# Eight late chunks of the adaptive modulation as unsplit fp32 products with stationary weights

## What was changed

Late slabs are no longer in the plan of splits. PE reads them unsplit from their ring of three buffers: eight fp32 products a slab, the 128 x 128 piece of weights stationary and the nine columns of the conditioning moving, and the result lies in bank 4 with channels on partitions. DVE adds the bias straight into mod and frees the bank. The copies of rows and the transposes are gone, the loads of late slabs follow those of their half tiles and wait for PE's use of the ring, and in the bn loop DVE's addition stands ahead of the tile's product.

```diff
         c, i = divmod(j, ADA_PARTS)
+        if c >= ADA_START:
+            if i == 0:
+                pl.use_pair(("ad", c), 2)
+            return
         pl.add_slab(("ad", c, "w", i), 2 * ADA_CHUNK)
         pl.step(("ad", c, "w", i), ("ad", c))
-        if i == 0 and c >= ADA_START:
-            pl.use_pair(("ad", c), 2)
-            pl.use_pair(("adt", c), 3)
...
+            load_to(pl.slab[("gr", NR - 1, "w", 0)])
+            for name in ("gb", "bn"):
+                for m in range(KD):
+                    for i, q in enumerate(later_slabs(name, m)):
+                        load_to(pl.slab[(name, m, "w", i)])
+                        n = q - START_SLABS
+                        if n >= ADA_RING:
+                            sp.wait_ge(late_used, n - ADA_RING + 1)
+                        sp.dma_start(ada_late[:, n % ADA_RING, :], w["w_ada"][q // ADA_PARTS, q % ADA_PARTS])\
+                            .then_inc(late_in[n % ADA_RING], 16)
...
+            def late_modulation(q):
+
+                c, i = divmod(q, ADA_PARTS)
+                n = q - START_SLABS
+                if i == 0:
+                    take_pair(("ad", c))
+                pe.wait_ge(late_in[n % ADA_RING], 16 * (n // ADA_RING + 1))
+                for kk in range(2):
+                    for t in range(ADA_CHUNK // P):
+                        at = kk * ADA_CHUNK + t * P
+                        mm = nc.tensor.matmul(ps[:, 4, t * NSEQ:(t + 1) * NSEQ], ada_late[:, n % ADA_RING, at:at + P],
+                                              csil[:, 2 * i + kk, :], start=i == 0 and kk == 0 and t == 0,
+                                              stop=i == ADA_PARTS - 1 and kk == 1, skip_group_check=True)
+                mm.then_inc(late_used, 1)
...
-            def turn_later(c):
-                pe.wait_ge(*pair_freed(("ad", c)))
-                dst, full = take_pair(("adt", c))
-                ada_turn(ada_row[:, c % 2, :], dst[:, 0, :], full)
...
-                project((name, m), parts, hi, lo, after=[lambda q=q: modulation(q) for q in later_slabs(name, m)],
-                        before_last=(lambda: turn_later(c)) if m % 2 == 0 and c >= ADA_START else None)
+                project((name, m), parts, hi, lo, after=[lambda q=q: modulation(q) for q in later_slabs(name, m)])
...
-            turn_later(ADA_CHUNKS - 1)
+            pe.wait_ge(*pair_freed(("ad", ADA_CHUNKS - 1)))
...
-            def modulation_rows(name, m):
-
-                c, i = divmod(later_slabs(name, m)[1], ADA_PARTS)
-                split_to(pl.slab[("ad", c, "w", i)] + AHEAD)
-                if i == ADA_PARTS - 1:
-                    act.wait_ge(multiplied, pl.tile_end[("ad", c)])
-                    if c >= ADA_START + 2:
-                        wait_pair(act, ("adt", c - 2))
-                    do(A(ada_row[:, c % 2, :], ps[0:2 * NSEQ, 4, :], ACT.Copy), *pair_freed(("ad", c)), wait=False)
...
             def ada_out(c):
-                wait_pair(dve, ("adt", c))
-                do(add_bias(c, 1, ps[:, 6, :]), *pair_freed(("adt", c)))
+                dve.wait_ge(late_used, ADA_PARTS * (c - ADA_START + 1))
+                t = ADA_CHUNK // P
+                bias = vcol("b_ada", t * c, t).unsqueeze(2).to_broadcast([P, t, NSEQ])
+                do(V.tensor_tensor(mod[:, t * c:t * (c + 1), :],
+                                   ps[:, 4, 0:t * NSEQ].rearrange("p (t c) -> p t c", c=NSEQ), bias, ALU.add),
+                   *pair_freed(("ad", c)))
...
                 if m and m % 2 == 0:
                     ada_out(ADA_START + m // 2 - 1)
-                c, i = divmod(later_slabs("gb", m)[1], ADA_PARTS)
-                split_to(pl.slab[("ad", c, "w", i)] + AHEAD)
             for m in range(KD):
                 ahead(("bn", m), 1)
+                if m % 2 == 0:
+                    ada_out(ADA_START + (KD + m) // 2 - 1)
                 wait_took(dve, ("gb", m))
                 wait_tile(dve, ("bn", m))
                 t, c = took(("bn", m))
                 do(V.tensor_tensor(halves(gbr[:, m, :]), halves(gbr[:, m, :]), out_tile(("bn", m)), ALU.mult), t, c,
                    wait=False)
-                if m % 2 == 0:
-                    ada_out(ADA_START + (KD + m) // 2 - 1)
-                c, i = divmod(later_slabs("bn", m)[1], ADA_PARTS)
-                split_to(pl.slab[("ad", c, "w", i)] + AHEAD)
             ada_out(ADA_CHUNKS - 1)
```

More of the change, by code:

```diff
@@ L364, in hybrid_layer_kernel @@
         rnn = ExitStack()
-        ada_row = sb(rnn, "ada_row", [2 * NSEQ, 2, ADA_CHUNK])
         ada_late = sb(rnn, "ada_late", [P, ADA_RING, COLS])
@@ L454, in hybrid_layer_kernel @@
         dve_step, act_step, pool_step = sem("dve_step"), sem("act_step"), sem("pool_step")
+        late_used = sem("late_used")
         row_ready, turned0, cond_ready = sem("row_ready"), sem("turned0"), sem("cond_ready")
@@ L548, in raw_slab @@
                         pl.kinds[kind][n - RAW] if n >= RAW else None)
[L549 to L553, removed]
+            return ada_raw[:, n, :], ada_in[n], 16, None
         def scores(j):
@@ L564, in rnn_memory_free @@
             eng.wait_ge(stored, 16)
-            wait_pair(eng, ("adt", ADA_CHUNKS - 1))
+            eng.wait_ge(late_used, ADA_PARTS * (ADA_CHUNKS - ADA_START))
         class Own:
@@ L604, in _ @@
             sp.dma_start(rg_w[:], w["w_rg"]).then_inc(rg_in, 16)
-            load_to(pl.slab[("bn", KD - 1, "w", 1)])
+            load_to(pl.slab[("gr", NR - 1, "w", 0)])
[8 more added lines that the diff above has]
+                            .then_inc(late_in[n % ADA_RING], 16)
             sp.wait_ge(last_saved, NR)
@@ L682, in modulation @@
                 c, i = divmod(q, ADA_PARTS)
-                if c >= ADA_START and i == 0:
-                    take_pair(("ad", c))
-                dst = ps[:, c if c < ADA_START else 4, :]
+                if c >= ADA_START:
+                    late_modulation(q)
+                    return
+                dst = ps[:, c, :]
                 s = pl.slab[("ad", c, "w", i)]
@@ L752, in _ @@
                 project(("gr", n), [KD], h_hi, h_lo)
-            def turn_later(c):
-                pe.wait_ge(*pair_freed(("ad", c)))
-                dst, full = take_pair(("adt", c))
-                ada_turn(ada_row[:, c % 2, :], dst[:, 0, :], full)
             recurrent_gates(NR - 1)
             def project_with_modulation(name, m, parts, hi, lo):
-                c = ADA_START + (m + (KD if name == "bn" else 0)) // 2 - 1
-                project((name, m), parts, hi, lo, after=[lambda q=q: modulation(q) for q in later_slabs(name, m)],
-                        before_last=(lambda: turn_later(c)) if m % 2 == 0 and c >= ADA_START else None)
+                project((name, m), parts, hi, lo, after=[lambda q=q: modulation(q) for q in later_slabs(name, m)])
             for m in range(KD):
@@ L1104, in _ @@
                 evacuate(("gb", m), gbr[:, m, :], ACT.Sigmoid, bias=vcol("b_gb", m))
-                modulation_rows("gb", m)
             for m in range(KD):
                 split_to(pl.slab[("bn", m, "w", 1)] + AHEAD)
-                modulation_rows("bn", m)
             def gn_squares(h):
```

## The program it belongs to

```python
mod = (jax.nn.silu(c) @ p['w_ada'] + p['b_ada'])[:, None, :]     # c: 9 x 1024, w_ada: 1024 x 6144
sh1, sc1, g1, sh2, sc2, g2 = jnp.split(mod, 6, axis=-1)
h = rmsnorm(x, p['norm_pre_mix']) * (1 + sc1) + sh1
...
gates = jax.nn.sigmoid((h @ p['w_mgate'] + p['b_mgate']).astype(f32))
ga, gb = jnp.split(gates, 2, axis=-1)
mixed = (ga * branch_ret + gb * branch_rnn) @ p['w_out']
x = x + g1 * rmsnorm(mixed, p['norm_post_mix'])
h2 = rmsnorm(x, p['norm_pre_ffn']) * (1 + sc2) + sh2
```

## The kernel as it stood

| | before |
|---|---|
| median of three runs | 1546.73 us (1546.11 to 1549.68) |
| profiled execution, span | 1542.5 us |
| PE busy over the span | 1422.0 us (92%) |
| DVE, ACT busy over the span | 859.4 us (56%), 568.5 us (37%) |
| 258 to 325 us: PE, DVE, ACT busy of 67.0 us; granted clock | 56.07, 51.44, 37.75; 0.95 |
| 325 to 436 us: PE, DVE, ACT busy of 111.0 us; granted clock | 110.23, 52.80, 41.60; 1.00 |
| PE's waits in 258 to 436 us | 7.4 (once) for xc, 3.5 (twice) for w_lo, 0.8 (once) for ada_row |

### Profiler output for the unedited kernel

One profiled execution on the slowest core, in us unless ns is written; L12 is line 12 of the kernel. 1 busy time (PEld: TensorE's weight loads), 2 busy tenths in 40 slices (PEclk: granted clock), 3 DMA queues, 4 the chain that ended last, 5 costly groups with the idle time before them and its releaser, 6 DMA issues.

```text
span 1542.5 us, 24001 instructions
## 1 busy us (share of the span) xinstructions
PE 1422.0 (92%) x10168; PEld 1311.7 (85%) x10168; DVE 859.4 (56%) x1022; ACT 568.5 (37%) x769; POOL 281.9 (18%) x352
## 2 busy tenths in 40 slices
PE   5798887899999999999999999999499999999994
PEld 2498777789999788889879988999399999999993
DVE  4699999844436367537635854773743333332224
ACT  5477666543333332323133232434332222212220
POOL 3364555100012313311320231000200000000002
PEclk9799998999999999999999999999699999999997
DMA  7122112465442524432541443223022222232321
GB/s 319 69 70 68 56 58 86 132 208 169 163 158 94 177 89 148 155 117 85 176 163 62 147 154 123 79 95 145 0 83 92 87 86 93 82 91 76 88 76 58
DMA packets 49499, 172.70 MB, mean 112 GB/s; under 512 B 5488, under 2 KB 5616, under 8 KB 49008
## 3 DMA queue, kind: packets, MB, share of 16 engines
q1 hardware_dynamic: 39024, 135.51, 26.9%
q0 software_dynamic: 9216, 33.56, 6.5%
q10 hardware_dynamic: 1152, 2.10, 0.4%
HBM read 149.82 MB, written 21.32 MB: 111 GB/s over the span
## 4 chain that ended last, share of the span: by engine, by line
PE 64%; DVE 6%; ACT 1%; issue 1%; ACTq 0%; DVEq 0%
PE ps L644 54%; PE ps L853 2%; PE ps L864 2%; PE ps L836 1%; PE ps L880 1%; PE ps L890 1%; PE ps L882 1%; DVE mo L1645 1%; DVE x_res L1646 1%; PE ps L711 1%; DVE s_lo L1458 0%; PE ps L793 0%; DVE rsn L1641 0%; PE ps L806 0%; DVE work L1523 0%
## 5 line engine op out<-in xcount | busy, mean ns | idle before, releaser
L644 PE MATMUL ps<-h_hi,w_hi 128*128 128x272 f32 x2240 | 475.8, 294 | 40.6 <-DVE w_lo L1276 22.3
L644 PE MATMUL ps<-h_hi,w_lo 128*128 128x272 f32 x2240 | 467.6, 291 | 0.0
L644 PE MATMUL ps<-h_lo,w_hi 128*128 128x272 f32 x2240 | 466.2, 290 | 0.0
L644 PEld LDWEIGHTS ps<-h_hi,w_hi 128*128 128x128 f32 x2240 | 359.2, 191 | 51.8 <-issue 39.6
L1276 DVE TENSOR_TENSOR w_lo<-raw,w_hi 128x1024 fp32r<-128x1024 f32 (+3 forms) x204 | 246.4, 1208 | 233.2 <-ACT w_hi L982 229.9
L644 PEld LDWEIGHTS ps<-h_lo,w_hi 128*128 128x128 f32 x2240 | 356.6, 191 | 0.0
L644 PEld LDWEIGHTS ps<-h_hi,w_lo 128*128 128x128 f32 x2240 | 354.0, 191 | 0.0
L982 ACT ACTIVATE w_hi<-raw 128x1024 fp32r<-128x1024 f32 (+3 forms) x204 | 203.0, 995 | 219.8 <-PE ps L644 178.1
L1811 POOL TENSOR_TENSOR mo<-mo,rsn 128x512 f32<-128x512 f32 x6 | 9.6, 1597 | 566.6 <-DVE rsn L1641 566.6
L1558 DVE SCALAR_TENSOR_TENSOR state<-state,ps 128x512 f32<-128x512 f32 x64 | 41.1, 684 | 111.3 <-PE ps L890 111.2
L644 PE MATMUL ps<-a_hi,w_hi 128*128 128x272 f32 x352 | 73.6, 291 | 2.1 <-DVE a_lo L1285 2.1
(11 more groups left out here) (228 smaller groups left out, 2010.5 us busy)
## 6 DMA issues: line engine op xcount, KB each, us to landing
raw<-in_w_head SPq DMA_DIRECT2D x48, 512.0 KB, 3.6
raw<-in_w_fin SPq DMA_DIRECT2D x44, 512.0 KB, 3.5
ada_late<-in_w_ada SPq DMA_DIRECT2D x32, 512.0 KB, 4.2
state<-in_state POOLq DMA_DIRECT2D x32, 512.0 KB, 4.2
out_rs<-state POOLq DMA_DIRECT2D x32, 512.0 KB, 3.5
raw<-in_w_rnn SPq DMA_DIRECT2D x24, 512.0 KB, 3.7
ada_raw<-in_w_ada SPq DMA_DIRECT2D x16, 512.0 KB, 14.4
raw<-in_w_bret SPq DMA_DIRECT2D x16, 512.0 KB, 3.5
```

The source lines that it names most:

```text
L644: mm = nc.tensor.matmul(dst[:, half, :], a, b[:, half * HALF:(half + 1) * HALF], start=first and j == 0, stop=last and j == 2)
```

## Measured

Run time went up by 4.3%.

The changed kernel takes 1614.12 us (median of four runs, 1612.72 to 1617.09) against 1548.02 us for the kernel before on the same chip: a ratio of 1.043, 95% interval 1.0417 to 1.0443, 66 us more. The forecast was 1563 us, 1553 to 1576; it had the side right and the size wrong by a factor of four.

What follows compares the result with a forecast made beforehand. PE was taken to bound the stretch from 258 to 436 us. Products plus 2, new waits and clock plus 21, turns minus 3.5 and split waits minus 3.5 gave net plus 16: 1563 us, range 1553 to 1576.

Steps and rivals of the forecast that it cites:

- PE bounds the stretch: From 258 to 436 us PE sets the pace, so the splits of 32 slabs leaving DVE and ACT are off the path.
- The products' pace: Late slabs on PE: 512 records at 0.06 us, 31 us, against 29 us before for 32 slabs: plus 2.
- The way to the other side: Late products on PE: 0.03 us a record saves 15 us, ending at 1547 us; chances: faster 0.09, within 0.3% 0.10.
- The new wait at the chunk start: PE waits for DVE's addition behind the next tile's splits: 2.2 us four times, about 1.7 twice, about 7 once.
- The clock: At the third gate tile, the long wait brings a lower clock, as in a stretch at 0.95: about 2 us more.
- the long wait: PE's wait at the third gate tile, where the last block's recurrence (5.4 us) stands between as well: about 7 us.
- The savings: In the late modulation, turns leave PE, minus 3.5 us, and PE's waits on split weights go, minus 3.5 us.

## Afterwards

### Why the prediction had the side right and the size wrong

The change made the kernel 66 us slower (1548.0 to 1614.1 us). The main causes are two, of about 29 and 45 us: unsplit fp32 products with 128 stationary columns, which go at the pace of their weight loads, and PE's seven waits (22.5 us) at the start of a chunk for DVE's addition of the chunk before, which cost as much again in clock. About 8 us that the change saves stand against them.

- **PE bounds the stretch, and the work taken from DVE and ACT is worth nothing by itself.** Right. DVE and ACT lost 39 and 34 us of busy time and nothing of it shows beyond PE's 3.5 us of waits for splits; with neighbouring chunks in two banks, so that the waits are gone, and one product of eight in each late slab the kernel took 1517.2 us, and the prices of PE's work and waits alone give 1548.4 - 29.1 + 7.2 - 8 = 1518.5.
- **The products' pace.** Wrong, the first large miss. The forecast took the transposes' 0.07 us from start to start as the nearest row, guessed 0.06 us a record and so 31 us against 29, plus 2. Measured are 0.113 us a record at full clock, 512 x 0.113 = 57.9 us against 32 x 0.91 = 29.1, plus 28.8. In a run that varied the shapes by chunk, 64 moving columns in place of nine left the 0.113 us as it was, 64 stationary columns in place of 128 gave 0.058, and 18 rows in place of 128 gave 0.112: the record is its weight load, and the load goes by stationary columns. The Trainium skill ("TensorE: Matmul & The Clock Gate", section "LDWEIGHTS (loading the stationary operand)") puts a load at columns / 1.2 ns whatever the number of rows, which as an estimate is 107 ns for 128 columns and 53 for 64; the run agrees within a tenth at full clock, with 113, 58 and, for 18 rows, 112 ns. At half clock, behind the 8.1 us wait, the loads stand 0.21 us apart. The transposes were no fit row: 18 rows alone do not make an ordinary product as quick.
- **The way to the other side, weight loads so well hidden that a record takes 0.03 us.** Did not come: with nine moving columns the load is not hidden, 0.113 us a record. The kernel's large products, with 272 moving columns, start 0.125 us apart.
- **The new wait at the chunk start.** Right in kind, place and number: PE waits at seven chunk starts for DVE's addition, which stands behind the splits, and moving the addition ahead of the splits, with nothing else changed, took all seven away (1568.4 us). The size was 22.5 us where 19 were forecast. One link was wrong: in the gate tiles the last split waits not for PE's half tile but for its slab's load, which SyncE now issues behind a load of a late slab that itself waits for PE; that made the two shorter of those waits 2.8 and 2.6 us in place of 1.7.
- **The clock.** Wrong, the second large miss. The forecast let only the long wait lower it, for 2 us. It fell to half (1.2 GHz) at every one of the seven waits and once more at the end. Taking away waits of 22.5 us, by neighbouring chunks in two banks, gave back 45.4 us (1568.8 us), so 22.9 us were clock; by the traces, outside the waits, 27.5 us of clock are missing with them and 2.1 without. With only one product of eight and the waits kept (1556.9 us), the clock still fell seven times, but 16 us of it were missing in all and not 31: the wait lowers it, the short products behind it keep it low, and run at half pace meanwhile.
- **The savings.** About right, as far as remainders show: forecast were 7 us for turns and split waits, and no run has them by themselves. What the other terms leave is 66.1 - 28.8 - 22.5 - 22.9 = -8.1 us; the run with two banks and one product of eight leaves 1517.2 - 1548.4 + 29.1 - 7.2 = -9.3 us.

Summed, the forecast had 2 + 19 + 2 - 7 = 16, the runs 28.8 + 22.5 + 22.9 - 8.1 = 66.1, the last term a remainder.

### What to carry to other kernels

Swapping the stationary and the moving operand is priced by stationary columns first: when few columns move (nine and 64 here), the weight load is the product, and an unsplit fp32 product pays it twice (2 x 0.113 us for 128 columns). Where an engine frees a buffer that PE waits for, that instruction belongs ahead of work that itself waits for PE or for a load; moving one addition up was worth 46 us here, as much as a second bank. And a wait on a busy PE can cost more than its length: seven waits of 2.1 to 8.1 us cost twice theirs here, as the clock fell with each, and 1.6 times (39.7 us for 24.2) with few short products behind them, while two of 1.7 and 1.8 us in the kernel before cost no clock.

### What was not expected of the hardware

- The load of fp32r weights takes as long as one of an unsplit product's two loads: 0.113 us for 128 columns. The kernel's large products, 0.125 us apart, are hardly slower than their loads.
- What PE did before the clock fell: in the kernel before, two waits of 1.7 and 1.8 us, between products that kept it busy, left the granted clock at 1.00 (PE busy 2.30 of 4 us from 304 to 308 us). In the kernel after, 24 of the 25 slabs of short products (1.85 us each) with no wait ahead of them brought no drop; but with 18 rows in place of 128, three of four slabs (1.86 us of weight loads) did, without a wait. In the run with one product of eight, waits of 2.1 to 3.6 us brought 0.5. And 1.85 us of short products with 0.3 us of waiting behind them, at the last slab, brought 0.5 too, where 0.9 us of waiting behind one product did not. No run varied the length of a wait in steps.
- Why the transposes of 18 rows are closer together (four in 0.42 us) than loads of 128 columns in an ordinary product stays open: neither their rows nor fp32 explain it, and their mode was not tried by itself. Each also leaves one record, where an unsplit product leaves two.
